# Sample rows of the first four output tiles: samples as 32-column weights in four strips, then four products that add the strips and turn them

**Profile.** How to read it: one execution, slowest core, us unless ns; L and a number is a source line. 1 busy time by engine, 2 the same in 40 slices (tenths; PEclk the granted TensorE clock), 3 DMA queues, 4 the chain that set the end, 5 groups by cost and what they waited for, 6 DMA issues and landing times.

```text
span 1022.0 us, 19230 instructions
## 1 busy us (share of the span) xinstructions
PE 964.4 (94%) x7148; PEld 816.7 (80%) x7148; DVE 648.7 (63%) x1398; ACT 403.5 (39%) x793; POOL 392.7 (38%) x330
## 2 busy tenths in 40 slices
PE   4999999999999969999799998999879999999995
PEld 3999989998899829999699868999757777764584
DVE  4799998899989779320662221153688888864403
ACT  5433443333333286221431101244557777751001
POOL 1698888788878779001020000000233333300000
PEclk9999999999999979999799998999879999999997
DMA  8334543454335360351158005221180000043002
GB/s 354 104 105 126 163 128 104 111 147 159 105 105 133 103 263 1 124 192 62 38 185 190 1 1 214 85 82 63 54 287 1 1 0 1 25 181 145 1 1 88
DMA packets 43016, 108.01 MB, mean 106 GB/s; under 512 B 20674, under 2 KB 21730, under 8 KB 38530
## 3 DMA queue, kind: packets, MB, share of 16 engines
q1 hardware_dynamic: 42658, 106.45, 32.0%
q10 hardware_dynamic: 288, 0.54, 0.1%
HBM read 81.87 MB, written 12.17 MB: 92 GB/s over the span
## 4 chain that ended last, share of the span: by engine, by line
PE 82%; DVE 7%; issue 4%; ACT 3%; POOL 3%; DMA 0%; DVEq 0%; ACTq 0%
PE ps L579 54%; PE ps L980 7%; PE ps L602 4%; PE ps L868 4%; POOL C L1781 3%; PE ps L756 3%; PE ps L856 2%; DVE SX L1565 1%; DVE KL L1534 1%; PE ps L548 1%; DVE C L1368 1%; PE ps L845 1%; PE ps L820 1%; PE ps L847 1%; PE ps L864 1%
## 5 line engine op out<-in xcount | busy, mean ns | idle before, releaser
L579 PE MATMUL ps<-Hh,ringAh 128*128 128x256 f32 (+1 forms) x768 | 161.2, 291 | 4.6 <-DVE Xl L1304 4.6
L1346 DVE SCALAR_TENSOR_TENSOR acc<-VP,tapc,acc 128x512 f32<-128x512 f32 x122 | 159.9, 1311 | 1.8 <-ACT acc L1092 1.7
L579 PE MATMUL ps<-Hh,ringAl 128*128 128x256 f32 (+1 forms) x768 | 159.4, 289 | 0.0
L579 PE MATMUL ps<-Xl,ringAh 128*128 128x256 f32 (+1 forms) x768 | 158.2, 287 | 0.0
L1744 POOL TENSOR_TENSOR ringAl<-ringA,ringAh 128x1024 fp32r<-128x1024 f32 x48 | 120.7, 2529 | 65.2 <-ACT ringAh L1058 58.0
L579 PEld LDWEIGHTS ps<-Hh,ringAh 128*128 128x128 f32 x768 | 123.3, 189 | 17.5 <-issue 17.5
L579 PEld LDWEIGHTS ps<-Xl,ringAh 128*128 128x128 f32 x768 | 124.1, 189 | 0.0
L579 PEld LDWEIGHTS ps<-Hh,ringAl 128*128 128x128 f32 x768 | 123.1, 189 | 0.0
L1346 DVE SCALAR_TENSOR_TENSOR ps<-VP,tapc,ps 128x512 f32<-128x512 f32 x138 | 102.9, 745 | 0.6
L868 PE MATMUL ps<-PTB,V 128*128 128x512 f32 (+3 forms) x256 | 91.0, 439 | 2.6 <-ACT PTB L1243 2.2
L579 PE MATMUL ps<-Hh,ringEh 128*128 128x256 f32 (+1 forms) x384 | 84.7, 303 | 7.1 <-DVE ringEl L1411 4.6
(11 more groups left out here) (239 smaller groups left out, 2017.6 us busy)
## 6 DMA issues: line engine op xcount, KB each, us to landing
ringA<-in_w_a SPq DMA_DIRECT2D x16, 1536.0 KB, 7.5
G<-VP SPq DMA_DIRECT2D x60, 260.0 KB, 4.8
ringE<-in_w_f SPq DMA_DIRECT2D x24, 512.0 KB, 3.5
ringC<-in_w_c SPq DMA_DIRECT2D x8, 1024.0 KB, 6.0
cache_cmp<-in_cache_cmp SPq DMA_DIRECT2D x32, 128.0 KB, 2.7
cache_sel<-in_cache_sel SPq DMA_DIRECT2D x16, 256.0 KB, 3.0
cache_win<-in_cache_win SPq DMA_DIRECT2D x1, 4096.0 KB, 13.6
out_win_s<-in_win_state SPq DMA_DIRECT2D x1, 4032.0 KB, 17.6
```

The lines of the kernel that those rows point to most:

```text
L579: mm = nc.tensor.matmul(dst, w, x[:, cols], start=begins, stop=ends)
L1346: nc.vector.scalar_tensor_tensor(tap_sum(k % 2), src, w, tap_sum(k % 2), ALU.mult, ALU.add).then_inc(conv_step, 1)
```

**Timings so far.**

- runs, median (lowest to highest): 1023.81 us (1022.68 to 1025.22), three runs
- profiled execution: 1023.85 us, span of the trace 1022.0 us
- granted clock of TensorE, mean over the span: 0.963
- busy shares: PE 94%, PEld 80%, DVE 63%, ACT 39%, POOL 38%

**Computes.**

```
y = (o * silu(z)) @ w_out      # attention output times gate, 1024 -> 1024, prompt (512 rows) and samples (32 rows)
x = x + y
out = rms_norm(x, final_norm_g)
```

**Change tried.** On TensorE the 32 narrow products between tiles 6 and 7 go. In their place:

- `sample_rows`, ahead of tile 6: the samples are the weights now (`ZT[:, kt, NP_:T]`, 128 x 32), and the output weights of tiles 0 to 3 stream as 512 columns (four runs of 128). Eight products: contraction tiles 0 to 3 go to the four strips of 32 partitions of bank 6, tiles 4 to 7 are added to them. The result has sample tokens on partitions, in four strips, each with the sum of two of the eight contraction tiles.
- ScalarE copies bank 6 (128 x 512) into `OS`, a tile of the sample attention that is no longer needed. It does this between the squares of tiles 4 and 5.
- `fold_rows`, between tiles 6 and 7: four products with `OS[:, m]` (128 x 128) as weights and a 128 x 32 matrix `fold` streaming, which has a one where row and column agree modulo 32. They add the four strips and turn the result, so that it lies in bank 6 as before.
- VectorE makes `fold` once, with a reduction of the identity matrix, behind the last head of the prompt's attention and ahead of the first scores of the samples.

```diff
+            def sample_rows():
+                pe.wait_ge(x2_added, 3)
+                for half in range(2):
+                    for j in range(4):
+                        kt = 4 * half + j
+                        mm = nc.tensor.matmul(ps[32 * j:32 * j + 32, 6, :], ZT[:, kt, NP_:T], WOq[:, :, kt, :],
+                                              start=(half == 0), stop=(half == 1))
+                mm.then_inc(rows_done, 1)
+
+            def fold_rows():
+                pe.wait_ge(fold_set, 1)
+                pe.wait_ge(rows_kept, 1)
+                for m in range(4):
+                    mm = nc.tensor.matmul(ps[:, 6, NS_ * m:NS_ * m + NS_], OS[:, m], fold[:], start=True, stop=True)
+                mm.then_inc(out2s_done, 1)
...
                     elif n == 6:
+                        sample_rows()
                         pe.wait_ge(os_kept, 8)
                     else:
-
-                        pe.wait_ge(x2_added, 4)
-                        for m in range(4):
-                            mm = out2(m, range(KT), [(ps[:, 6, NS_ * m:NS_ * m + NS_], slice(NP_, T))])
-                        mm.then_inc(out2s_done, 1)
+                        fold_rows()
                         sum_out(0)
                         sum_out(1)
...
             for i, n in enumerate((4, 5, 6)):
+                if n == 5:
+                    act.wait_ge(rows_done, 1)
+                    nc.scalar.activation(OS[:].rearrange("p w q -> p (w q)"), ps[:, 6], ACT.Copy).then_inc(rows_kept, 1)
                 act.wait_ge(x2_added, n + 1)
                 square_out(i, n)
...
             gate_head(7, 1)
+            nc.vector.tensor_reduce(fold[:], ident[:].rearrange("p (j c) -> p c j", j=4), AX.X, ALU.add).then_inc(fold_set, 1)
             dve.wait_ge(sbias_in, 16)
```

More of the change, by code:

```diff
@@ L206, in build @@
         vcd = at("vcd", [P, 2, P], s)
+        fold = at("fold", [P, 32], SMT + 3072)
         s = SMX
@@ L390, in build @@
         x2_added = sem("x2_added")
+        fold_set = sem("fold_set")
+        rows_done = sem("rows_done")
+        rows_kept = sem("rows_kept")
         out2s_done = sem("out2s_done")
```

**Estimate beforehand.** TensorE, busy for 94% of the span, was taken as the bound. Strips 1.86, fold 0.86, sums 0.55 and tile 7 7.33 make 10.60 us against 20.17, saving 9.57: 1023.85 to 1014.3 us, range 1013.0 to 1017.0.

**Effect.** Faster: a run takes 0.85% less time than it did.

The changed kernel ran in 1015.5 us (median of 4, 1013.89 to 1015.76) against 1023.87 us (median of 4, 1022.68 to 1025.22): a ratio of 0.9915 with an interval of [0.9897, 0.9932], so 0.7 to 1.0% faster. A second series gave 1012.77 us (median of 4) against 1023.74 us (median of 24), 0.9894 [0.9872, 0.9917].

A forecast was written before the change was run, and what follows sets the result against it.

The forecast's parts named there:

- Strips: Ahead of tile 6: 16 instructions, four strips side by side, 1.72 us plus 0.14 for going in and out, 1.86 us.
- The reading of L929: For the strips' streamed weights: four runs apart cost nothing, since L929 has a median of 391 ns for either kind of key.
- Fold: Between tiles 6 and 7: four products, eight narrow instructions, 0.86 us at clock 1.00, at most 1.46.
- Sums: Two sums between the fold and tile 7: 16 instructions, 0.55 us at clock 1.00.
- the slow rival: Strips pull the clock down, so tiles 6 and 7 and all between run at 0.50: 1028.2 us; chance 2%.
- Tiles: Tile 7 takes 7.33 us at clock 1.00, as tile 6; tile 6 stays as it is, only moved behind the strips.
- the 0.14 for the change of shape: At the strips ahead of tile 6: going into the strips and out costs 0.14 us, as in L602.
- The clock: Stays at 1.00 through strips, fold, sums and tile 7, saving 2.50 us on tile 7 and 0.45 on the sums.
- Covers: ScalarE's 0.58 us copy hides under tile 6, VectorE's reduction (up to 0.42) in a wait; other engines' work costed at nothing.

The follow-up runs named there:

- one strip: Changed kernel with all eight contraction tiles added up in one strip of 32 partitions in place of four: 1020.31 us, ratio to the kernel before 0.9972.
- the two blocks: Kernel before, without strips and fold, its 32 narrow products split into 16 ahead of tile 6 and 16 ahead of tile 7: 1020.31 us, ratio 0.9963.
- the first experiment: The changed kernel run again unaltered, on one chip with three other experiments: 11.0 us below the kernel before, stretch from tile 5's end to the late sums 18.33 us.

**Why the prediction was right.**

The median of 1015.5 us lies in the range, 1.2 us above the forecast. By its steps, on the first profile:

- *Strips*: 1.86 us forecast, 1.85 measured; side by side, as one strip showed (6.98). Four runs of 128 columns cost nothing against one run: eight instructions take 0.858 us here as in L602. The reading of L929 in the prediction proves less than it seems to, since it compared durations of single instructions, and these are the same for strips side by side and in turn.
- *Fold*: 0.86 forecast, 0.90 measured. *Sums*: 0.55 forecast, 0.61 measured. For the fold I had divided a window by the records in it, some of them cut by its ends. By their starts in the trace of the kernel before, the narrow loads lie 0.112 us apart at 1.00 and 0.213 at 0.50, not 0.107 and 0.18; eight at 0.112 are 0.90. The loads of tile 7 at 0.50 lie 0.45 us apart, not 0.40, so a tile at half clock costs some 7 us more and not 5.5, and the slow rival was priced too low. The forecast does not use that price.
- *Tiles*: 7.33 forecast, 7.44 and 7.53 measured. This is where the sum was too low: tile 6 behind the strips and tile 7 behind the sums take 0.1 and 0.2 us more than a tile between tiles, and tile 5 ahead of the strips 0.1 more. I had the 0.14 for the change of shape once, with the strips, and not for the tiles beside them. Tile 7's 0.2 is not new: the two blocks have it too (7.53), so before it was part of the 9.83, and the clock's price on tile 7 is 2.30 us, not 2.50. Together with fold and sums it makes the stretch 18.33 us in place of 17.93.
- *The clock*: forecast to stay at 1.00, and it did, in both profiles of the changed kernel. Its price in the kernel before I put at 2.50 us for tile 7 and 0.45 for the sums; the two blocks show 4.88 us, because the last of the narrow products ran at 0.50 as well (2.26 us). In the sum this stood under the products (6.62 us), of which only 4.3 is left when the clock is taken out. The total does not depend on that division, so a total that came out says nothing for it: here the prediction was right on the sum and wrong on its parts.
- *Covers*: all held. The copy's price without cover is 0.84 us in place of the 0.58 that I named: the hand-overs to ScalarE and back belong to it.
- *The 1.5 us* by which the profiled execution is above the forecast: 0.40 in the stretch as above, about 0.1 behind it (the spread of the root takes 0.62 us in L559, 0.51 before), and 1.00 ahead of it. Of that 0.90 is there already at 917 us, where the kernels don't differ, and 0.10 is tile 5 ahead of the strips.

That the median of the runs came within 1.2 us is in part luck: the executions differ by up to 3.3 us ahead of the stretch, whatever the kernel. Part of that goes with the granted clock from 620 to 660 us, as shown under the first experiment; why the clock reads 0.96 in some executions and 0.91 in others stays open, and so do the 1.7 us at 355 us. The profiled execution of the second series was one of the early ones, so its 11 us says no more of the change than the first series' 8.4; the stretch says 9.2, and 9.1 with tile 5.

**What to carry to other kernels.**

When a narrow stage precedes a wide one on TensorE, look at the granted clock in both: a block of thin products can be charged for twice, and breaking it up with a wide tile gave that half back without removing any work (4.88 us here, between two profiled executions). Where the moving side is 32 columns, swap the operands so that the 32 columns are the weights and the long side streams, put four contraction tiles into the four strips, and let products with a 0/1 matrix add and turn them; here 9.3 us became 1.85 + 0.90. Take the price of strips from the distance of their starts, not from the duration of one, and put a wide tile between the strips and the copy's reader.

**What the runs showed of the hardware that was not expected.**

- TensorE was busy without a gap in the narrow block and its clock fell all the same, after 4.8 us in the kernel before and after some 5.6 us in the kernel with the block ahead of tile 6. The price of such a fall differs: 27.50 - 22.62 = 4.88 us in the one profile, 26.03 - 22.62 = 3.41 us in the other. Which property of the narrow products brings the clock down, no run here separates.
- The kernel before spreads with its clock: of its 24 runs the fastest, 1020.54 us, had a mean granted clock of 0.970 and the slowest, 1027.02 us, 0.960. The changed kernel's four runs beside them were within 0.53 us, at 0.969 to 0.972.
- In the first profile after, the clock fell while the root was being spread at the end (0.85 at 1005.0 to 1005.5 us), and that step (L559; L555 in the kernels without strips) took 0.62 us, in the second 0.84, in the other five experiments' profiles 0.51 or 0.52.
